# End of a layer reordered: block 0 is finished among block 1's last half rows, one piece of weights is loaded earlier, and two one-hot sets come from one comparison

## The chip, the cores and the metric

One core of a Trainium2 chip runs the whole program. It has TensorE (PE; PEld is its weight load), VectorE (DVE), ScalarE (ACT), GpSimd (POOL) and SyncE (SP, which here issues DMAs). The metric is the device time of one execution in microseconds (us), the median over runs. Less is better.

## The reference, cut to what matters

Two layers, 256 tokens, width 2048, float32. After a mixer part, each layer runs a retrieval network over 128 x 128 experts:

```python
    x = x + hybrid_mixer(rms_norm(x, norm_mix[l]), ...)
    h = rms_norm(x, norm_ffn[l])
    x = x + peer_ffn(h, peer_query[l], peer_sub_keys[l], peer_u[l], peer_v[l])
# peer_ffn: 8 heads pick 16 experts each out of 16384: idx, gate; then per token
    pre = jnp.einsum('td,thkd->thk', xb, expert_u[ib])
    act = jax.nn.gelu(pre.astype(jnp.float32), approximate=False) * gb
    return jnp.einsum('thk,thkd->td', act.astype(xb.dtype), expert_v[ib])
# rms_norm(x, g) = x * rsqrt(mean(x*x) + eps) * g, and once more at the very end
```

## The kernel before

The 256 tokens are two blocks of 128 (b = 0 and 1), one token per partition. The engines run programs of their own and meet at semaphores, so each engine's order is exactly the order in which its code is written. The change is all in the end of a layer, the sum over `expert_v`. It is computed in two ways at once:

- **Upper half of the width (columns 1024 to 2047): half rows.** Each token has 128 picks, so there are 256 half rows of 128 x 1024 (512 KB): row r is pick r % 128 of block r // 128. POOL gathers each by an indirect DMA (`fetch_v`, L1444) into one of six buffers, and DVE multiplies it by its gate and adds it into `xs` (`add_row`, L2132), which frees the buffer. Rows 0 to 23 are summed on PE instead, so DVE does 24 to 255.
- **Lower half (columns 0 to 1023): tiles.** The 16384 experts are 128 tiles of 128 experts. For each block a matrix A[b] (experts x tokens, sparse) is built, and PE multiplies it with each tile (`dense`, L967; two matmuls of 512 columns a tile and block, of which each leaves two records). SP loads the tiles (`load_tile`, L515, 512 KB each) into four buffers, each when PE has used the one before. Sums stay in PSUM banks 0 to 3. The last four tiles (TAIL) are multiplied for block 0 first, then for block 1.

A[1] is built in the **one-hot stage**: 32 steps n, each for four tokens. `make_hot(n)` on DVE writes two sets of 4 x 128 one-hot rows in `hot`: set 0 marks the low half of each picked expert's number (one comparison of 512 elements, L2119), set 1 marks the high half and is scaled by the gate (four instructions of 128 elements that compare and multiply, L2123). PE multiplies the two (`build`, L951), ACT copies the result to A[1] (L1353). After each second step DVE adds one half row, and PE multiplies one early tile for block 0. (A[0] was built earlier, with one-hots made by ACT.)

Names: `turned_picks` holds gates and the two number halves, transposed. `raw0`, `hi0` and `lo0` lie where A[0] has its columns for tiles 0 to 15, 16 to 31 and 32 to 47. A weight **piece** is 1 MB; it is loaded into `raw` or `gain`, rounded to `hi` by ACT (`round_piece`, L1060), and the rest goes to `lo` by DVE (`split_piece`, L1541). Piece 0 of the next layer is loaded after the last tile; piece 2 waits until piece 0 is split.

Then, before: after row 255 DVE splits piece 0, adds block 0's lower half from PSUM (L2182), ACT squares it for the norm (L1359), DVE normalises block 0 (L1520), adds block 1's lower half (L2190), and so on; PE transposes the normalised blocks (L575, four slabs a block), ACT and DVE take each slab as `hT_hi` (L1044) and `hT_lo` (L1529), and the projection of the next layer begins (L592). In the last layer the normalised blocks are stored instead.

Of the kernel before, what the change touches and what calls it, by code (L numbers as in the profile page):

```python
# [137 lines left out]
def trunk(nc, x, norm_mix, w_in, w_out, attn_sinks, hgrn_lb_logits, hgrn_out_norm, mlstm_conv, mlstm_i_bias,  # L138
          mlstm_f_bias, norm_ffn, peer_query, peer_sub_keys, peer_u, peer_v, norm_final, consts, out):
    with ExitStack() as ctx:  # L140
# [193 lines left out]
        x1_final = signal("x1_final", 2)  # L334
# [110 lines left out]
        def _(sp):  # L445
# [3 lines left out]

            for l in range(DEPTH):  # L450
                def load_piece(p):

                    j, q = p // 4, p % 4
                    mat, c0, n = (w_in, SLABS[j][1], SLABS[j][2]) if j < NS else (w_out, (j - NS) * 512, 512)
                    if p >= RAWS:

                        stop_until(sp, "sp", lo_ready.sem, lo_ready.upto(l, p - RAWS + 1))
                    dst = landing(p)[:, 0:QC * n].rearrange("p (c n) -> p c n", c=QC)
                    src = layer_of(mat, l)[:, q * QC * P:(q + 1) * QC * P, :].rearrange("a (c p) n -> p (a c) n", p=P)
                    m = n if j != KV else 2 * P  # L460
                    sp.dma_start(dst[:, :, 0:m], src[:, :, c0:c0 + m]).then_inc(second_loaded.sem if p == 1 else raw_loaded[p % RAWS].sem, 16)
                    if j == KV:
                        g = COLS["gates"]
                        sp.dma_start(dst[:, :, m:n], src[:, :, g:g + 2 * NH]).then_inc(raw_loaded[p % RAWS].sem, 16)


# [6 lines left out]
                stop_until(sp, "sp", tiles_used.sem, tiles_used.upto(l, 0) if l == 0 else tiles_used.upto(l - 1, 16))  # L473
                load_piece(0)
# [8 lines left out]
                if l > 0:  # L483
                    load_piece(2)
                stop_until(sp, "sp", turned.sem, turned.upto(l, 4))
                load_piece(1)
                if l == 0:
                    load_piece(2)
                stop_until(sp, "sp", gain_used.sem, gain_used.upto(l, 1))
                for p in range(3, IN_PIECES + 4):  # L490
                    load_piece(p)
# [9 lines left out]
                for p in range(IN_PIECES + 4, PIECES):  # L501
                    load_piece(p)
# [52 lines left out]
                for i in range(TILES, NKEYS):  # L555
                    load_tile(i)

# [7 lines left out]
        def _(pe):  # L565
# [51 lines left out]
            for l in range(DEPTH):  # L617
# [314 lines left out]
                def turn_picks(b):  # L932
# [4 lines left out]
                    for w, m in enumerate((pre[:, b, :], i12[:, b, 0, :], i12[:, b, 1, :])):  # L937
# [102 lines left out]
        def _(act):  # L1040
# [40 lines left out]
            for l in range(DEPTH):  # L1081
# [245 lines left out]
                def make_hot(n):  # L1327
# [3 lines left out]
                    for w, source in ((0, 2), (1, 1)):  # L1331
# [24 lines left out]
                def square_part(b, a, n, k):  # L1356
                    act.drain()
                    spare = hn[:, 1, a:a + n] if b == 1 and a < DENSE else PS[:, 4:6, :].rearrange("p r n -> p (r n)")[:, 0:n]
# [32 lines left out]
                for b in range(NB):  # L1391
                    act.wait_ge(upper_final.sem, upper_final.upto(l, b + 1))
                    square_part(b, DENSE, DENSE, 0)
# [4 lines left out]
                for o in range(2):  # L1398
                    act.wait_ge(x1_final.sem, x1_final.upto(l, o + 1))
                    a = square_part(1, 512 * o, 512, 1 + o)  # L1400
                a.then_inc(sumsq_ready.sem, 1)
# [61 lines left out]
        def _(dve):  # L1463
# [36 lines left out]
            def variance(b, stage):  # L1500
# [3 lines left out]
                dve.tensor_reduce(ss[:, cols], ssq[:, cols, 0:2 + b], AX_X, ALU.add)  # L1504
# [55 lines left out]
            for l in range(DEPTH):  # L1560
# [554 lines left out]
                def make_hot(n):  # L2115
# [72 lines left out]
                for o in range(2):  # L2188
# [3 lines left out]
                if l + 1 < DEPTH:  # L2192
                    take_mix(l + 1, range(4))
# [3 lines left out]
                if l + 1 < DEPTH:  # L2197
                    take_mix(l + 1, range(4, 8))
# [25 lines left out]
```

## Time and profile before

| | |
|---|---|
| time, median of 3 runs | 3443.8 us (3440.85 to 3444.68) |
| the profiled execution | 3447.81 us, its span 3446.0 us |
| DVE busy | 2708.8 us (79%) |
| PE busy | 2411.6 us (70%) |
| POOL busy | 1597.0 us (46%) |
| ACT busy | 841.1 us (24%) |
| DMA traffic | 1127.88 MB, mean 327 GB/s |

The shares are averages over very different stages: a layer takes about half of the span, and its last third is the stage described above. What a step costs there is read from that stretch alone. Times in the rows below are from the span's start, in us.

### The profile page before, as it was taken

What the parts mean: (1) busy time and instruction counts of PE and PEld (TensorE: products, weight loads), DVE (VectorE), ACT (ScalarE), POOL (GpSimd) and SP (SyncE); (2) the same over time, 40 slices, a digit from 0 to 9 for tenths busy, and PEclk for the clock granted to TensorE, in tenths of its full rate; (3) what the DMA queues carried; (4) which work ended last, traced back from release to release, by engine and by line L of the source; (5) the groups of instructions that cost most, each with busy time, mean ns of one, the idle gap of its engine ahead of it and who ended that gap; (6) DMA issues with size and microseconds to landing.
All of it is one profiled execution on the core that took longest, in us unless ns stands there. A gap on an engine that the chain in (4) does not pass through costs nothing.

```text
span 3446.0 us, 30242 instructions
## 1 busy us (share of the span) xinstructions
PE 2411.6 (70%) x9951; PEld 1642.8 (48%) x9951; DVE 2708.8 (79%) x3641; ACT 841.1 (24%) x1568; POOL 1597.0 (46%) x1028
## 2 busy tenths in 40 slices
PE   7999996702540089999889998966025401899997
PEld 7888785601330053444389787855013201434443
DVE  5776599998899995666667866999988999856666
ACT  4454400004780020000044554000057700200000
POOL 0000056656765625767600000566567655367775
PEclk9999998856765599999989999988567655999998
DMA  5445599999999979999945465999999999799998
GB/s 187 161 158 184 185 394 391 393 364 364 400 389 370 388 243 410 409 407 409 373 140 167 136 206 192 394 389 397 366 362 404 394 362 373 261 409 408 407 409 336
DMA packets 281982, 1127.88 MB, mean 327 GB/s; under 512 B 28952, under 2 KB 41440, under 8 KB 215264
## 3 DMA queue, kind: packets, MB, share of 16 engines
q0 software_dynamic: 147456, 805.37, 58.9%
q1 hardware_dynamic: 134368, 320.56, 25.7%
q8 instruction: 79, 1.29, 0.2%
q14 instruction: 79, 0.65, 0.1%
HBM read 1123.74 MB, written 2.10 MB: 327 GB/s over the span
## 4 chain that ended last, share of the span: by engine, by line
DVE 32%; DMA 22%; PE 22%; issue 11%; POOL 8%; DVEq 4%; ACT 1%; POOLq 0%; SPq 0%; ACTq 0%
DVE work L2066 18%; PE PS L592 18%; DMA late<-in_peer_v_dram,idx 12%; DMA work<-in_peer_u_dram,idx 6%; POOL work L1431 4%; DMA hn<-in_peer_v_dram,idx 4%; POOL late L1444 3%; DVE xs L2132 2%; DVEq L1956 2%; DVE cst L2123 2%; POOL hn L1444 1%; DVE cst L2119 1%; PE PS L951 1%; DVE gain L1957 1%; DVE gain L1958 1%
## 5 line engine op out<-in xcount | busy, mean ns | idle before, releaser
L1431 POOL DMA_INDIRECT work<-in_peer_u_dram,idx x512 | 851.1, 1662 | 1405.7 <-DVEq L2034 871.5
L2066 DVE CUSTOM_DVE_ANT_0 work<-work,hn 128x2048 f32<-128x2048 f32 x512 | 1150.7, 2288 | 69.8 <-DMA work<-in_peer_u_dram,idx 52.8
L1444 POOL DMA_INDIRECT late<-in_peer_v_dram,idx x344 | 501.0, 1457 | 287.1 <-DVEq L2133 200.5
L2132 DVE SCALAR_TENSOR_TENSOR xs<-late,pre,xs 128x1024 f32<-128x1024 f32 x312 | 400.5, 1284 | 224.3 <-DMA late<-in_peer_v_dram,idx 219.3
L938 PE MATMUL PS<-cst,pre 128*128 128x128 f32 x4 | 1.9, 475 | 580.8 <-DVEq L2113 580.8
L1444 POOL DMA_INDIRECT hn<-in_peer_v_dram,idx x168 | 244.7, 1456 | 134.2 <-DVEq L2133 89.1
L2132 DVE SCALAR_TENSOR_TENSOR xs<-hn,pre,xs 128x1024 f32<-128x1024 f32 x152 | 195.1, 1284 | 110.3 <-DMA hn<-in_peer_v_dram,idx 109.0
L938 PEld LDWEIGHTS PS<-cst,pre 128*128 128x128 f32 x4 | 0.7, 182 | 581.9 <-DVEq L2113 581.9
L592 PE MATMUL PS<-hi,hT_hi 128*128 128x512 f32 (+1 forms) x704 | 275.8, 392 | 3.1 <-DVE lo L1541 3.1
L967 PE MATMUL PS<-late 128*128 128x512 f32 x576 | 272.4, 596 | 1.1 <-DMA late<-in_peer_v_dram 1.1
L592 PE MATMUL PS<-lo,hT_hi 128*128 128x512 f32 (+1 forms) x704 | 269.6, 383 | 0.0
L592 PE MATMUL PS<-hi,hT_lo 128*128 128x512 f32 (+1 forms) x704 | 269.4, 383 | 0.0
L967 PE MATMUL PS<-late,work 128*128 128x512 f32 x512 | 246.2, 604 | 13.7 <-DMA late<-in_peer_v_dram 13.5
L967 PE MATMUL PS<-hn,work 128*128 128x512 f32 x512 | 243.4, 599 | 8.6 <-DMA hn<-in_peer_v_dram 8.6
L1060 ACT ACTIVATE hi<-raw 128x2048 fp32r<-128x2048 f32 (+1 forms) x60 | 111.2, 1854 | 532.9 <-DMA raw<-in_w_in_dram 481.6
L951 PEld LDWEIGHTS PS<-cst 128*128 128x128 f32 x1024 | 157.7, 230 | 166.6 <-ACT cst L1341 82.6
L951 PE MATMUL PS<-cst 128*128 128x128 f32 x1024 | 172.2, 322 | 92.1 <-ACT cst L1341 67.0
L967 PE MATMUL PS<-hn,late 128*128 128x512 f32 x448 | 212.2, 596 | 4.7 <-DMA hn<-in_peer_v_dram 4.7
L1541 DVE TENSOR_TENSOR lo<-raw,hi 128x2048 fp32r<-128x2048 f32 (+1 forms) x60 | 133.3, 2221 | 88.5 <-PE PS L592 68.5
L592 PE MATMUL PS<-hT_hi,hi 128*128 128x256 f32 x576 | 168.6, 293 | 19.8 <-DVE lo L1897 15.1
L1541 DVE TENSOR_TENSOR lo<-gain,hi 128x2048 fp32r<-128x2048 f32 (+1 forms) x58 | 128.6, 2217 | 59.1 <-PE PS L592 43.8
L967 PEld LDWEIGHTS PS<-late 128*128 128x128 f32 x576 | 107.7, 192 | 125.1 <-issue 122.3
(328 smaller groups left out, 4278.2 us busy)
## 6 DMA issues: line engine op xcount, KB each, us to landing
late<-in_peer_v_dram SPq DMA_DIRECT2D x160, 512.0 KB
hn<-in_peer_v_dram SPq DMA_DIRECT2D x128, 512.0 KB
raw<-in_w_in_dram SPq DMA_DIRECT2D x40, 1024.0 KB, 5.0
gain<-in_w_in_dram SPq DMA_DIRECT2D x38, 1024.0 KB, 5.0
raw<-in_w_out_dram SPq DMA_DIRECT2D x16, 1024.0 KB, 5.2
gain<-in_w_out_dram SPq DMA_DIRECT2D x16, 1024.0 KB, 5.2
work<-in_peer_query_dram SPq DMA_DIRECT2D x16, 512.0 KB, 7.1
query_raw<-in_peer_query_dram SPq DMA_DIRECT2D x8, 1024.0 KB, 10.7
```

Of the source, the lines that this page charges most:

```text
L592: mm = pe.matmul(dst, left[a], right[b], start=(first and i == 0), stop=(last and i == 2))
L951: mm = pe.matmul(PS[:, 6 + n % 2, u * NKEYS:(u + 1) * NKEYS], hot[:, n % 2, 0, u, :], hot[:, n % 2, 1, u, :], start=True, stop=True)
L967: mm = pe.matmul(PS[:, 2 * b + o, :], A[b][:, i, :], vtile[slot][:, o * 512:(o + 1) * 512], start=(i == 0), stop=(i == NKEYS - 1))
L1060: act.activation(hi[p % HIS][:, 0:width(p)].bitcast(F32R), landing(p)[:, 0:width(p)], ACT.Copy).then_inc(hi_ready.sem, 1)
L1431: pool.indirect_dma_start(out=urow[r % URING], out_offset=None, in_=experts, in_offset=bass.IndirectOffsetOnAxis(ap=idx[:, b, k:k + 1], ax ...
L1444: pool.indirect_dma_start(out=vrow[r % VRING], out_offset=None, in_=halves_v, in_offset=bass.IndirectOffsetOnAxis(ap=idx[:, b, k:k + 1], a ...
L1541: dve.tensor_tensor(lo[p % LOS][:, 0:width(p)].bitcast(F32R), landing(p)[:, 0:width(p)], hi[p % HIS][:, 0:width(p)], ALU.subtract).then_in ...
L1956: dve.drain()
L1957: dve.max_index(idx[:, 0:8], vals[:, 0:8], src)
L2066: dve.tensor_tensor_reduce(u, u, hn[:, b, :], 1.0, 0.0, ALU.mult, ALU.add, pre[:, b, r % PICKS:r % PICKS + 1]).then_inc(u_free.sem, 1)
L2123: d = dve.tensor_scalar(hot[:, n % 2, 1, u, :], const("iota"), turned_picks[:, 1, t:t + 1], turned_picks[:, 0, t:t + 1], ALU.is_equal, ALU ...
L2132: dve.scalar_tensor_tensor(out=x, in0=vrow[r % VRING], scalar=pre[:, b, k:k + 1], in1=x, op0=ALU.mult, op1=ALU.add)
```

## The change

1. `make_hot`: both sets come from one comparison of 2 x 4 x 128 = 1024 elements, then a drain, then one multiplication of 512 elements that scales set 1. The picks' halves are transposed in the other order, so that sets and sources match.
2. The half rows: after row 249 DVE adds block 0's lower half; rows 250 and 251; block 0's variance; block 1's lower half (in one instruction of 1024 instead of two of 512); block 0 is normalised; rows 252 to 255; then block 1's variance and norm, and then all eight slabs of `hT_lo`. ACT squares block 1's upper half last, and takes all eight slabs after block 1's square root.
3. Piece 0 of the next layer is loaded by SP after tile 64, and split by DVE after row 208 (V_ROWS - 48). Piece 2 is so no longer held back by the split.

```diff
@@ SP
+                    if l + 1 < DEPTH and i == NKEYS // 2:
+                        load_piece(l + 1, 0)
@@ make_hot (DVE)
-                    dve.tensor_tensor(hot[:, n % 2, 0], bc(const("iota").unsqueeze(1), [P, BATCH, NKEYS]),
-                                      bc(turned_picks[:, 2, ts].unsqueeze(2), [P, BATCH, NKEYS]), ALU.is_equal)
-                    for u in range(BATCH):
-                        t = BATCH * n + u
-                        d = dve.tensor_scalar(hot[:, n % 2, 1, u, :], const("iota"), turned_picks[:, 1, t:t + 1], turned_picks[:, 0, t:t + 1],
-                                              ALU.is_equal, ALU.mult)
-                    d.then_inc(hot1_ready.sem, 1)
+                    k4 = [P, 2, BATCH, NKEYS]
+                    dve.tensor_tensor(hot[:, n % 2], bc(const("iota").unsqueeze(1).unsqueeze(1), k4),
+                                      bc(turned_picks[:, 1:3, ts].unsqueeze(3), k4), ALU.is_equal)
+                    dve.drain()
+                    dve.tensor_tensor(hot[:, n % 2, 1], hot[:, n % 2, 1], bc(turned_picks[:, 0, ts].unsqueeze(2), [P, BATCH, NKEYS]), ALU.mult
+                                      ).then_inc(hot1_ready.sem, 1)
@@ the end of a layer (DVE)
-                for r in range(SUMMED + NHOT // 2 + 1, V_ROWS):
+                for r in range(SUMMED + NHOT // 2 + 1, V_ROWS - 6):
                     add_row(r)
-                if l + 1 < DEPTH:
-                    split_piece(l + 1, 0)
+                    if l + 1 < DEPTH and r == V_ROWS - 48:
+                        split_piece(l + 1, 0)
...
                 dve.drain().then_inc(x0_final.sem, 1)
+                add_row(V_ROWS - 6)
+                add_row(V_ROWS - 5)
                 variance(0, sumsq_ready.upto(l, 2))
+                dve.wait_ge(tiles_used.sem, tiles_used.upto(l, NKEYS))
+                dve.tensor_tensor(xs[:, 1, 0:DENSE], xs[:, 1, 0:DENSE], bank(2, 2), ALU.add).then_inc(x1_final.sem, 1)
                 invert(0, std_ready.upto(l, 2))
                 normalise(l + 1, 0)
-                dve.wait_ge(tiles_used.sem, tiles_used.upto(l, NKEYS))
-                for o in range(2):
-                    r = xs[:, 1, o * 512:(o + 1) * 512]
-                    dve.tensor_tensor(r, r, bank(2 + o), ALU.add).then_inc(x1_final.sem, 1)
-                dve.drain()
-                if l + 1 < DEPTH:
-                    take_mix(l + 1, range(4))
+                for r in range(V_ROWS - 4, V_ROWS):
+                    add_row(r)
                 variance(1, sumsq_ready.upto(l, 3))
                 invert(1, std_ready.upto(l, 3))
                 normalise(l + 1, 1)
                 if l + 1 < DEPTH:
-                    take_mix(l + 1, range(4, 8))
+                    take_mix(l + 1, range(8))
                     split_piece(l + 1, 1)
```

DVE's order in the one-hot stage, first steps. `cst` is where `hot` lies, `qp_odd` is `turned_picks`, `xs<-late` a half row. Before:

```order
L2132 SCALAR_TENSOR_TENSOR xs<-late,pre,xs 128x1024
L2119 TENSOR_TENSOR cst<-cst,qp_odd 128x512
L2123 TENSOR_SCALAR cst<-cst,qp_odd 128x128 x4
L2119 TENSOR_TENSOR cst<-cst,qp_odd 128x512
L2123 TENSOR_SCALAR cst<-cst,qp_odd 128x128 x4
L2132 SCALAR_TENSOR_TENSOR xs<-late,pre,xs 128x1024
```

And now:

```order
L2129 SCALAR_TENSOR_TENSOR xs<-late,pre,xs 128x1024
L2118 TENSOR_TENSOR cst<-cst,qp_odd 128x1024
L2121 TENSOR_TENSOR cst<-cst,qp_odd 128x512
L2118 TENSOR_TENSOR cst<-cst,qp_odd 128x1024
L2121 TENSOR_TENSOR cst<-cst,qp_odd 128x512
L2129 SCALAR_TENSOR_TENSOR xs<-late,pre,xs 128x1024
```

A step has two instructions in place of five, the first of them twice as long.

DVE's order where the first layer ends (the L1529 rows are the slabs). Before:

```order
L2132 SCALAR_TENSOR_TENSOR xs<-late,pre,xs 128x1024 x4
L1541 TENSOR_TENSOR lo<-raw,hi 128x2048
L2180 TENSOR_SCALAR layer_base<-layer_base 128x2
L2182 TENSOR_TENSOR xs<-xs,PS 128x1024
L1504 TENSOR_REDUCE ss<-ssq 128x1
L1506 TENSOR_SCALAR ss<-ss 128x1
L1512 RECIPROCAL rstd<-rms 128x1
L1520 SCALAR_TENSOR_TENSOR hn<-xs,rstd,gain 128x1024 x2
L2190 TENSOR_TENSOR xs<-xs,PS 128x512 x2
L1529 TENSOR_TENSOR hT_lo<-PS,hT_hi 128x4x128 x4
```

And now:

```order
L2179 TENSOR_TENSOR xs<-xs,PS 128x1024
L2129 SCALAR_TENSOR_TENSOR xs<-hn,pre,xs 128x1024 x2
L1502 TENSOR_REDUCE ss<-ssq 128x1
L1504 TENSOR_SCALAR ss<-ss 128x1
L2185 TENSOR_TENSOR xs<-xs,PS 128x1024
L1510 RECIPROCAL rstd<-rms 128x1
L1518 SCALAR_TENSOR_TENSOR hn<-xs,rstd,gain 128x1024 x2
L2129 SCALAR_TENSOR_TENSOR xs<-late,pre,xs 128x1024 x4
L1502 TENSOR_REDUCE ss<-ssq 128x1
L1504 TENSOR_SCALAR ss<-ss 128x1
L1510 RECIPROCAL rstd<-rms 128x1
L1518 SCALAR_TENSOR_TENSOR hn<-xs,rstd,gain 128x512 x4
```

Six rows now stand behind block 0's and block 1's lower halves, four of them behind block 0's norm as well.

SP's order around tile 64 of the first layer, now (before, only the tiles stood here, and the raw piece stood between the last tile and the load of `cst`):

```order
L514 DMA hn<-in_peer_v_dram 128x1024 x2
L514 DMA late<-in_peer_v_dram 128x1024
L460 DMA raw<-in_w_in_dram 128x4x512
L514 DMA late<-in_peer_v_dram 128x1024
L514 DMA hn<-in_peer_v_dram 128x1024 x2
```

One piece of 1 MB stands among the tiles of 512 KB.

## Rows read from the trace of the kernel before

**Rows 1.** Busy time by stretch, both one-hot stages, the tiles behind the first.

```profile
core 0: us, PE busy (x) PEld busy (x) DVE busy (x) ACT busy (x) POOL busy (x), PEclk, DMA share, GB/s
1208.00:1274.60 66.60, 57.47 (x290) 36.54 (x289) 64.82 (x155) 17.38 (x30) 13.12 (x14) 1.00 0.68 225
...
1290.00:1690.00 400.00, 391.59 (x907) 170.94 (x906) 245.01 (x192) 0.00 (x0) 276.17 (x190) 1.00 1.03 409
...
2913.00:2988.00 75.00, 63.16 (x307) 41.05 (x308) 72.88 (x175) 18.39 (x31) 15.01 (x16) 0.94 0.70 232
```

**Rows 2.** Timeline of DVE, one-hot stage: start, length, what, [idle before].

```profile
1201.05 0.68 DVE L2119 TENSOR_TENSOR cst<-cst,qp_odd 128x512 f32<-128x512 f32 x1
1201.65 1.10 DVE L2123 TENSOR_SCALAR cst<-cst,qp_odd 128x128 f32<-128x128 f32 x4
1202.68 1.27 DVE L2132 SCALAR_TENSOR_TENSOR xs<-late,pre,xs 128x1024 f32<-128x1024 f32 x1
1204.07 0.69 DVE L2119 TENSOR_TENSOR cst<-cst,qp_odd 128x512 f32<-128x512 f32 x1
```

**Rows 3.** Timeline of PE, one-hot stage.

```profile
1216.92 1.16 PE L951 MATMUL PS<-cst 128*128 128x128 f32 x8 [0.46 <-DVE cst L2123]
1217.91 1.88 PE L967 MATMUL PS<-late 128*128 128x512 f32 x4
```

**Rows 4.** Groups of DVE instructions by shape: count, busy us, mean ns.

```profile
L2123 DVE TENSOR_SCALAR cst<-cst,qp_odd 128x128 f32<-128x128 f32 x256 | 72.2, 367 | 0.0
L1772 DVE TENSOR_TENSOR work<-work,rinv 128x1024 f32<-128x1024 f32 x12 | 14.7, 1225 | 1.2 <-issue 0.4
```

**Rows 5.** Timeline of DVE: a comparison, a drain, a multiplication elsewhere.

```profile
1001.59 0.69 DVE L2019 TENSOR_TENSOR gain<-gain,cst 128x512 f32<-128x512 f32 x1
1002.36 0.69 DVE L2022 TENSOR_TENSOR gain<-gain 128x512 f32<-128x512 f32 x1
```

**Rows 6.** Timeline of PE right behind the one-hot stage.

```profile
1281.55 3.78 PE L967 MATMUL PS<-late,work 128*128 128x512 f32 x4 [3.12 <-DMA late<-in_peer_v_dram]
```

**Rows 7.** Timeline of DVE where the first layer ends.

```profile
1707.30 1.28 DVE L2132 SCALAR_TENSOR_TENSOR xs<-late,pre,xs 128x1024 f32<-128x1024 f32 x1 [1.52 <-DMA late<-in_peer_v_dram,idx]
...
1719.06 1.28 DVE L2132 SCALAR_TENSOR_TENSOR xs<-late,pre,xs 128x1024 f32<-128x1024 f32 x1 [0.49 <-DMA late<-in_peer_v_dram,idx]
1720.56 2.29 DVE L1541 TENSOR_TENSOR lo<-raw,hi 128x2048 fp32r<-128x2048 f32 x1 [0.22 <-issue]
...
1726.25 2.48 DVE L1520 SCALAR_TENSOR_TENSOR hn<-xs,rstd,gain 128x1024 f32<-128x1024 f32 x2
...
1734.72 2.74 DVE L1520 SCALAR_TENSOR_TENSOR hn<-xs,rstd,gain 128x512 f32<-128x512 f32 x4
...
1739.94 0.69 DVE L1529 TENSOR_TENSOR hT_lo<-PS,hT_hi 128x512 fp32r<-128x512 f32 x1 [0.16 <-ACT hT_hi L1044]
```

**Rows 8.** Timeline of PE there.

```profile
1700.24 3.30 PE L967 MATMUL PS<-hn,late 128*128 128x512 f32 x4 [1.94 <-DMA hn<-in_peer_v_dram]
...
1707.19 3.60 PE L967 MATMUL PS<-hn,work 128*128 128x512 f32 x8
...
1735.62 3.65 PE L575 MATMUL PS<-cst,hn 128*128 128x128 f32 x16 [4.30 <-DVE hn L1520]
```

**Rows 9.** Timeline of SP's DMA issues there.

```profile
1693.58 0.38 SPq L461 DMA_DIRECT2D raw<-in_w_in_dram  x1
```

**Rows 10.** Timeline of DVE at the end of the program.

```profile
3422.23 2.69 DVE L2132 SCALAR_TENSOR_TENSOR xs<-hn,pre,xs 128x1024 f32<-128x1024 f32 x2
...
3439.26 0.16 DVE L1504 TENSOR_REDUCE ss<-ssq 128x1 f32<-128x3 f32 x1 [1.03 <-ACT hn L1359]
...
3440.15 2.74 DVE L1520 SCALAR_TENSOR_TENSOR hn<-xs,rstd,gain 128x512 f32<-128x512 f32 x4
```

**Rows 11.** Timeline of ACT there: one square.

```profile
3432.47 1.03 ACT L1359 ACTIVATE PS<-xs 128x1024 f32<-128x1024 f32 x1 [0.26 <-DVEq L2183]
```

**Rows 12.** Timeline of PE at the end of the program, last tiles.

```profile
3421.41 3.60 PE L967 MATMUL PS<-hn,work 128*128 128x512 f32 x8
```

More of the change, by code:

```diff
@@ L333, in trunk @@
         x0_final = signal("x0_final", 1)
-        x1_final = signal("x1_final", 2)
+        x1_final = signal("x1_final", 1)
         sumsq_ready = signal("sumsq_ready", 3, start=NB)
@@ L448, in _, with load_piece @@
             sp.dma_start(xs[:, 0, :], x[0, 0:P, :]).then_inc(x_loaded[0].sem, 16)
-            for l in range(DEPTH):
[L451 to L464, printed above, removed]
+            def load_piece(l, p):
+                j, q = p // 4, p % 4
+                mat, c0, n = (w_in, SLABS[j][1], SLABS[j][2]) if j < NS else (w_out, (j - NS) * 512, 512)
+                if p >= RAWS:
+                    stop_until(sp, "sp", lo_ready.sem, lo_ready.upto(l, p - RAWS + 1))
+                dst = landing(p)[:, 0:QC * n].rearrange("p (c n) -> p c n", c=QC)
+                src = layer_of(mat, l)[:, q * QC * P:(q + 1) * QC * P, :].rearrange("a (c p) n -> p (a c) n", p=P)
+                m = n if j != KV else 2 * P
+                sp.dma_start(dst[:, :, 0:m], src[:, :, c0:c0 + m]).then_inc(second_loaded.sem if p == 1 else raw_loaded[p % RAWS].sem, 16)
+                if j == KV:
+                    g = COLS["gates"]
+                    sp.dma_start(dst[:, :, m:n], src[:, :, g:g + 2 * NH]).then_inc(raw_loaded[p % RAWS].sem, 16)
+            for l in range(DEPTH):
                 if l == 0:
@@ L471, in _ @@
                     sp.dma_start(xs[:, 1, :], x[0, P:2 * P, :]).then_inc(x_loaded[1].sem, 16)
-                stop_until(sp, "sp", tiles_used.sem, tiles_used.upto(l, 0) if l == 0 else tiles_used.upto(l - 1, 16))
-                load_piece(0)
+                if l == 0:
+                    load_piece(l, 0)
                 sp.dma_start(cst[:, KEPT:NCONST], consts[:, KEPT:]).then_inc(consts_loaded.sem, 16)
@@ L483, in _ @@
                 if l > 0:
-                    load_piece(2)
+                    load_piece(l, 2)
                 stop_until(sp, "sp", turned.sem, turned.upto(l, 4))
-                load_piece(1)
+                load_piece(l, 1)
                 if l == 0:
-                    load_piece(2)
+                    load_piece(l, 2)
                 stop_until(sp, "sp", gain_used.sem, gain_used.upto(l, 1))
                 for p in range(3, IN_PIECES + 4):
-                    load_piece(p)
+                    load_piece(l, p)
                 stop_until(sp, "sp", mixed.sem, mixed.upto(l, 2))
@@ L501, in _ @@
                 for p in range(IN_PIECES + 4, PIECES):
-                    load_piece(p)
+                    load_piece(l, p)
                     if p % 2 == 1 and p < IN_PIECES + 4 + 2 * QP:
@@ L936, in turn_picks @@
                         pe.wait_ge(evicted.sem, evicted.upto(l, NHOT))
-                    for w, m in enumerate((pre[:, b, :], i12[:, b, 0, :], i12[:, b, 1, :])):
+                    for w, m in enumerate((pre[:, b, :], i12[:, b, 1, :], i12[:, b, 0, :])):
                         t = pe.transpose(PS[:, 7, w * P:(w + 1) * P], m, ident)
@@ L1330, in make_hot @@
                         act.wait_ge(built.sem, built.upto(l, n - 1))
-                    for w, source in ((0, 2), (1, 1)):
+                    for w, source in ((0, 1), (1, 2)):
                         for u in range(BATCH):
@@ L1357, in square_part @@
                     act.drain()
-                    spare = hn[:, 1, a:a + n] if b == 1 and a < DENSE else PS[:, 4:6, :].rearrange("p r n -> p (r n)")[:, 0:n]
+                    spare = hn[:, 1, a:a + n] if b == 1 else PS[:, 4:6, :].rearrange("p r n -> p (r n)")[:, 0:n]
                     return act.activation(spare, xs[:, b, a:a + n], ACT.Square,
@@ L1390, in _ @@
                     round_piece(l + 1, 0)
-                for b in range(NB):
-                    act.wait_ge(upper_final.sem, upper_final.upto(l, b + 1))
-                    square_part(b, DENSE, DENSE, 0)
+                act.wait_ge(upper_final.sem, upper_final.upto(l, 1))
+                square_part(0, DENSE, DENSE, 0)
                 act.wait_ge(x0_final.sem, x0_final.upto(l, 1))
@@ L1397, in _ @@
                 act.activation(rms[:, 0:1], ss[:, 0:1], ACT.Sqrt).then_inc(std_ready.sem, 1)
-                for o in range(2):
-                    act.wait_ge(x1_final.sem, x1_final.upto(l, o + 1))
-                    a = square_part(1, 512 * o, 512, 1 + o)
-                a.then_inc(sumsq_ready.sem, 1)
-                if l + 1 < DEPTH:
-                    take_mix(l + 1, range(4))
+                act.wait_ge(x1_final.sem, x1_final.upto(l, 1))
+                square_part(1, 0, DENSE, 0)
+                act.wait_ge(upper_final.sem, upper_final.upto(l, 2))
+                square_part(1, DENSE, DENSE, 1).then_inc(sumsq_ready.sem, 1)
                 act.wait_ge(var_ready.sem, var_ready.upto(l, 3))
@@ L1503, in variance @@
                 cols = slice(b, b + 1)
-                dve.tensor_reduce(ss[:, cols], ssq[:, cols, 0:2 + b], AX_X, ALU.add)
+                dve.tensor_reduce(ss[:, cols], ssq[:, cols, 0:2], AX_X, ALU.add)
                 dve.drain()
@@ L2197, in _ @@
                 if l + 1 < DEPTH:
-                    take_mix(l + 1, range(4, 8))
+                    take_mix(l + 1, range(8))
                     split_piece(l + 1, 1)
```

3 lines of the change are left out of this document (removed).

## The prediction

> **What bounds the kernel now.** I read the end of a layer in three views. First busy time by stretch [rows 1]. In the one-hot stage DVE is busy 64.82 of 66.60 us while the DMA engines have a share of 0.70 and PE has 57.47: DVE sets the pace, in both layers (72.88 of 75 us in the second). In the tiles behind it (400 us) the DMA engines are full, 1.03 at 409 GB/s; PE is nearly full too, 391.59; DVE has only 245.01 us of work. So work added to DVE costs time in the first stretch and nearly nothing in the second, and bytes cost time in the second.
>
> Then the timeline of one pair of steps [rows 2]: comparison at 1201.05, the four small ones at 1201.65, the half row at 1202.68, the next comparison at 1204.07. A step is 1202.68 - 1201.05 = 1.63 us, the half row 1.39, a pair of steps 2 x 1.63 + 1.39 = 4.65 (4.70 with the start of a pair). 32 steps and 16 half rows make 75 us, the stage's length. PE waits for DVE in it, 0.46 us before a build [rows 3].
>
> Last the end of the layer, as one chain across engines: the last half row ends at 1720.34, the split of piece 0, block 0's norm, block 1's norm, slabs, and the projection can start when the last slab is done at 1739.94 + 0.69 = 1740.6 [rows 7]. PE was through with the tiles at 1710.8 [rows 8].
>
> **Part 1: the one-hot sets.** A comparison of 1024 elements isn't in this trace, but two-input instructions of that size are, broadcast inputs too, 1.225 us in the mean [rows 4]. Behind it comes a drain: elsewhere a comparison of 0.69 us at 1001.59 and the multiplication that needs it at 1002.36 are 0.77 apart, so the drain leaves a gap of 0.08 [rows 5]. Without a drain the next instruction starts before the end of the one before: 0.60 after a comparison of 512 elements [rows 2]; I take that for the multiplication. New step: 1.225 + 0.08 + 0.60 = 1.905 us; old step 1.63. Each costs 0.275 more, 64 of them 17.6 us, and all of it is on the path: nothing else ends later than DVE there, and each transfer or matmul behind the stage starts that much later. Bounds: if the gap of the drain were no more than the overlap without one, the step is 1.225 - 0.08 + 0.60 = 1.745, 0.11 more, 7 us in all; if both instructions took their full length and 0.19 between them, 1.225 + 0.19 + 0.68 = 2.1, 0.47 more, 30 us. The middle value has the nearest row, one with the same two operations.
>
> PE gets its operands later by the same amounts and stays behind DVE: a pair costs it two builds and one tile, some 0.99 + 0.99 + 1.72 = 3.7 us [rows 3], against 5.2 now.
>
> The Trainium skill, VectorE: DVE Perf Modes, section Rules for kernel authors, says to make the number of instructions small, because each pays for emptying the pipe. Two in place of five would then be a gain; the rival "lengths" below says how much. The trace speaks against it here: four of them take 1.10 us from start to end [rows 2] though their mean length is 367 ns [rows 4], so they overlap, and the 512 elements added cost more.
>
> **Part 2: the end of a layer.** The order decides it, so I run the chain anew from the end of row 249. Before, that is 1707.30 + 1.28 = 1708.6 [rows 7] (rows 250 to 255 stand behind it, six). Block 0's product is done at 1703.5, block 1's at 1710.8 [rows 8], so neither new wait of DVE is held: it needs them at 1708.6 and 1713.5. The first-layer end then runs: add 1.2 with drain, 1709.9; rows 250 and 251, whose data limited them before, until 1713.1; variance 0.4; add of block 1, 1714.8 (1.2); reciprocal 0.2; norm of block 0 2.5 [rows 7], 1717.5; four half rows at 1.4 each [rows 2], 1723.1. Their data was there: the last row could start at 1719.06 before. Then ACT squares the upper half, 1.03 and about 0.2 for its sum [rows 11], 1724.4; from the sum to the start of the norm is 3440.15 - 3439.26 = 0.9 [rows 10], so block 1's norm starts at 1725.2 where it started at 1734.72: 9.5 earlier. Some of that goes back. The slabs of block 0 are now taken behind the norm on DVE, and the four transposes of block 1 need their banks: norm until 1728.0, first slab 1728.7, four transposes 3.65 [rows 8] until 1732.3, ACT and DVE for the last slab 0.6 and 0.7, 1733.7. Before: 1740.6. Gain 6.9 us. The gain holds the split of piece 0 (2.29), which leaves this chain for row 208, a stretch where DVE waits 155 of 400 us; the rows' buffers should cover it, at most 2.3 are paid there. Behind this chain the projection is bound as before.
>
> **Part 3: piece 0 among the tiles.** Before, it was issued at 1693.58 [rows 9], when the last tiles were on their way. Now it goes among full DMA engines: 1.05 MB at 409 GB/s is 2.6 us by which the half rows fall behind. That would be paid back at the end of the stretch, but there piece 2, no longer held, takes its place, also 1.05 MB. So +2.6. Bounds: 0 if the last rows aren't held by bandwidth (their buffers hold six), and 2.6 plus one stall of PE of up to 3 us, if tile 65 behind the piece comes too late; PE has 5 us of room before DVE asks for its sums.
>
> **The end of the program.** The same chain without pieces and slabs: row 249 ends at 3422.1 [rows 10]; 1.3 for the add, 2.8 for two rows, 0.4, 1.2 for block 1's add (its product is done at 3425.0, needed at 3426.6 [rows 12]), 0.2, 2.5, four rows 5.6, square 1.3, 0.9: norm of block 1 at 3438.3, before 3440.15. Gain 1.8. It is less than in the first layer since there is no split to take out, and rows 250 to 255 came closely there.
>
> **The sum** is 17.6 - 6.9 + 2.6 - 1.8 = +11.5 us. From the profiled 3447.8 that makes 3459.3; the median of the runs shown lies 4.0 below the profiled execution, so I forecast 3455.3.
>
> **The rivals.**
> - *The stage costs little.* If the drain hides in the overlap (the lower bound, +7) and the half rows aren't held by bandwidth at the end (0 in place of 2.6), the sum is 7 - 6.9 - 1.8 = -2: 3442, within 0.2%. For it: DVE's instructions do overlap [rows 2]. Against it: the pair in rows 5. 15 in 100, with all other ways to end within 0.2%.
> - *Lengths add (faster).* If a step costs the sum of its instructions' lengths, the old one is 0.68 + 4 x 0.367 = 2.15, the new one 1.225 + 0.69 = 1.92, and the stage gains 0.23 x 64 = 15 us; with the ends -21, 3423. It decides once the new step is under 1.62: then the stage adds nothing, and the ends (-6.1) carry the change to 0.2%. That is also what the skill's rule above would give. Against it: the old step measures 1.63, not 2.15, and the new one can't be less than its 1536 elements, 1.22 + 0.5. 6 in 100.
> - *PE's clock falls in the stage (far slower).* PE has 0.46 us pauses there at a granted clock of 1.00 [rows 1, 3], the higher level (2.4 GHz). After a pause of 3.12 us the next four matmuls took 3.78 us where 1.88 is usual, the lower level (1.2 GHz) [rows 6, 3]. Pauses would grow to about 1 us. If the clock fell, a pair would take PE 7.4 us, more than DVE's 5.2: +2.2 x 32 = 70 us more, 3525. The pauses stay far under the one of rows 6: 4 in 100.
> - *Tiles or rows stall behind the piece and the split:* up to 5 us more, 3460, 8 in 100, in the range.
>
> **How the numbers follow.** Forecast 67 in 100, within about 3449 to 3462. Faster by over 0.2% (6.9 us, about what a measurement can tell): 0.07. Within: 0.16. Slower: 0.77. The range reaches down into the first rival, 3445, and up by half of the stage's upper bound, 3465; outside are the other half, the fast case and the clock.
>
> **What would show it.** One-hot stage: a comparison of about 1.22, the multiplication 1.3 behind it, pairs 5.2 apart, stage 84 us. End of the first layer: block 1's norm some 9.5 us closer to row 249's start than the 27.4 of before, last slab 6.9 closer; no idle of DVE in front of either new wait. Row 249 later than the stage explains: the piece. I am wrong if the step is under 1.83 us (then the sum is below 0.2%), or if DVE waits for `dense_done`.

## The result and the profile after

| | before | changed |
|---|---|---|
| time, median of 10 runs each | 3445.3 us (3440.9 to 3452.8) | 3460.1 us (3455.5 to 3464.8) |
| ratio to before | | 1.0040 (95% interval 1.0031 to 1.0050) |
| the profiled execution | 3447.8 us | 3462.4 us, its span 3460.5 us |

The change makes the kernel slower by 14.8 us, 10.7 to 17.2 by the interval of the ratio. A second set of five runs, on another occasion, gave 1.0035 (1.0021 to 1.0048).

Busy time by stretch of the changed kernel, the columns as in [rows 1]: the whole first one-hot stage, and the tiles behind it.

```profile
1199.20:1281.10 81.90, 62.88 (x308) 40.47 (x308) 77.72 (x79) 18.44 (x31) 21.16 (x16) 0.97 0.61 207
...
1298.00:1698.00 400.00, 387.90 (x893) 169.15 (x892) 245.99 (x192) 3.06 (x3) 270.85 (x190) 1.00 1.03 409
```

Before, the stage (from the first comparison to the first half row behind the last step) ran from 1199.41 to 1273.21, 73.8 us:

```profile
1199.41 0.69 DVE L2119 TENSOR_TENSOR cst<-cst,qp_odd 128x512 f32<-128x512 f32 x1 [0.19 <-issue]
...
1205.76 0.67 DVE L2119 TENSOR_TENSOR cst<-cst,qp_odd 128x512 f32<-128x512 f32 x1
...
1273.21 2.68 DVE L2132 SCALAR_TENSOR_TENSOR xs<-hn,pre,xs 128x1024 f32<-128x1024 f32 x2
```

It now takes 81.9. With the last half row in it, as the prediction counts, that is 75.2 and 83.3 us. DVE is still busy for nearly all of it, with 79 instructions where there were 175, and PE has the same 63 us of work, at a mean clock of 0.97. In the tiles the DMA engines are as full as before [rows 1].

DVE's timeline in the stage, to be read beside [rows 2]:

```profile
1201.13 1.22 DVE L2118 TENSOR_TENSOR cst<-cst,qp_odd 128x1024 f32<-128x1024 f32 x1
1202.43 0.69 DVE L2121 TENSOR_TENSOR cst<-cst,qp_odd 128x512 f32<-128x512 f32 x1
1203.04 1.28 DVE L2129 SCALAR_TENSOR_TENSOR xs<-late,pre,xs 128x1024 f32<-128x1024 f32 x1
1204.43 1.23 DVE L2118 TENSOR_TENSOR cst<-cst,qp_odd 128x1024 f32<-128x1024 f32 x1
```

The comparison is 1.22 long, the drain leaves a gap of 0.08, and 0.61 after the multiplication's start the next instruction starts: 1.91 a step. (A drain makes the next DVE instruction wait until the one in front is through; without it the next one starts 0.08 before that one's end, as behind the multiplication.)

DVE's timeline where the first layer ends, beside [rows 7]. Row 249 starts at 1718.12; block 0's add, two rows, the variance, block 1's add, block 0's norm and four rows stand behind it:

```profile
1718.12 1.28 DVE L2129 SCALAR_TENSOR_TENSOR xs<-late,pre,xs 128x1024 f32<-128x1024 f32 x1 [0.29 <-DMA late<-in_peer_v_dram,idx]
1719.52 0.17 DVE L2177 TENSOR_SCALAR layer_base<-layer_base 128x2 f32<-128x2 f32 x1
1719.60 1.21 DVE L2179 TENSOR_TENSOR xs<-xs,PS 128x1024 f32<-128x1024 f32 x1
1720.93 2.69 DVE L2129 SCALAR_TENSOR_TENSOR xs<-hn,pre,xs 128x1024 f32<-128x1024 f32 x2
...
1724.05 1.21 DVE L2185 TENSOR_TENSOR xs<-xs,PS 128x1024 f32<-128x1024 f32 x1
...
1725.41 2.48 DVE L1518 SCALAR_TENSOR_TENSOR hn<-xs,rstd,gain 128x1024 f32<-128x1024 f32 x2
1727.81 5.49 DVE L2129 SCALAR_TENSOR_TENSOR xs<-late,pre,xs 128x1024 f32<-128x1024 f32 x4
1734.69 0.15 DVE L1502 TENSOR_REDUCE ss<-ssq 128x1 f32<-128x2 f32 x1 [1.39 <-ACT hn L1360]
...
1735.59 2.74 DVE L1518 SCALAR_TENSOR_TENSOR hn<-xs,rstd,gain 128x512 f32<-128x512 f32 x4
...
1743.56 0.69 DVE L1527 TENSOR_TENSOR hT_lo<-PS,hT_hi 128x512 fp32r<-128x512 f32 x1 [0.16 <-ACT hT_hi L1045]
```

No idle time stands in front of either add: the two new waits hold nobody in this execution. The only idle time of over 0.3 us behind row 249 is the 1.39 us for ACT's last square. From the end of row 249 to the last slab it takes 1744.25 - 1719.40 = 24.9 us where it took 1740.63 - 1708.58 = 32.1. And PE's timeline in the middle of the tiles shows what was not there before:

```profile
1495.29 1.88 PE L968 MATMUL PS<-late,work 128*128 128x512 f32 x4
1501.03 3.46 PE L968 MATMUL PS<-late 128*128 128x512 f32 x4 [3.86 <-DMA late<-in_peer_v_dram]
```

That is the tile behind the piece, and four matmuls at the lower clock after the pause. SP had issued the piece at 1483.91.

### The profile page after: what moved, and what is told of

Read it like the earlier page. It is cut to its first block, busy times and chain, and to the rows that moved or that the text cites. A ratio compares the mean times of both kernels' runs of the same rounds, so it can differ in the third digit from the quotient of the medians.

```text
span 3460.5 us, 30102 instructions
## 1 busy us (share of the span) xinstructions
PE 2411.0 (70%) x9951; PEld 1641.5 (47%) x9951; DVE 2722.0 (79%) x3447; ACT 840.4 (24%) x1564; POOL 1609.4 (47%) x1028
## 3 DMA queue, kind: packets, MB, share of 16 engines
q8 instruction: 79, 1.29, 0.2%
## 4 chain that ended last, share of the span: by engine, by line
DVE 31%; DMA 23%; PE 22%; issue 11%; POOL 7%; DVEq 4%; ACT 1%; POOLq 0%; SPq 0%; ACTq 0%
PE PS L593 18%; DVE work L2064 17%; DMA hn<-in_peer_v_dram,idx 8%; DMA work<-in_peer_u_dram,idx 7%; DMA late<-in_peer_v_dram,idx 7%; POOL work L1429 4%; DVE xs L2129 3%; POOL late L1442 3%; DVEq L1954 2%; DVE cst L2121 1%; DVE cst L2118 1%; DVEq L2120 1%; DVE gain L1955 1%; POOL hn L1442 1%; PE PS L952 1%
## 5 line engine op out<-in xcount | busy, mean ns | idle before, releaser
L1429 POOL DMA_INDIRECT work<-in_peer_u_dram,idx x512 | 864.8, 1689 | 1393.0 <-DVEq L2032 861.1
```

The source lines that it names most:

```text
L1429: pool.indirect_dma_start(out=urow[r % URING], out_offset=None, in_=experts, in_offset=bass.IndirectOffsetOnAxis(ap=idx[:, b, k:k + 1], ax ...
```

## The experiments

All kernels are compared below by four stretches, cut from DVE's timeline of each profiled execution: the first one-hot stage; from its end to the last slab (the first end); from there to the second one-hot stage; and from the second stage's end to the start of block 1's norm (the last end). The ends of row 249 and of PE's last product are given from the end of the first stage. Each line is one execution.

```
                               stage  row249  PE done  first end  between  stage 2  last end
before                          73.8   435.4    437.6      467.4   1174.2     73.8     451.5
changed                         81.9   438.3    440.7      463.1   1178.6     81.9     449.9
changed, again                  81.9   435.6    442.6      462.9   1173.8     82.0     448.3
part 1 alone                    82.0   437.5    435.0      467.7   1171.3     82.3     452.9
parts 2 and 3 alone             73.8   440.2    440.1      465.0   1173.5     73.8     450.2
part 3 alone                    73.8   438.0    440.6      467.7   1171.4     73.8     450.7
two comparisons                 84.5   437.0    441.6      461.8   1170.9     84.1     450.6
2 and 3, piece 2 held           73.8   439.9    438.2      464.8   1170.2     73.8     448.6
2 and 3, all loads held         73.8   436.1    437.1      460.9   1172.0     73.8     450.1
part 2 alone                    73.8   436.4    433.9      462.0   1171.5     73.8     449.0
gates on ACT                    65.0   437.6    445.4      465.6   1170.3     64.8     450.9
gates on ACT, all held          63.6   436.3    445.0      465.2   1177.2     63.9     452.7
gates on ACT, part 2, held      65.0   434.4    437.8      462.3   1169.4     64.9     453.5
```

The stage is the same to 0.1 us in most kernels with the same code in it; the exceptions are 0.4 us in part 1 alone and 1.4 us between the kernels with the gates on ACT (63.6 and 65.0). The stretch between scatters by 9 us, with no order by what was changed. Row 249 scatters too: the two executions of the changed kernel are 2.7 us apart in it, so a difference of 2 to 3 us between two lines shows nothing by itself.

A closer measure of what delays the last rows is the time from the end of row 242 to the end of row 249, in the first layer, where weights and constants of the next layer are loaded, and in the second, where nothing is:

```
                               layer 1  layer 2  difference
before                           15.9     12.8      3.1
changed                          16.0     13.0      3.0
changed, again                   14.7     11.0      3.7
part 1 alone                     16.3     12.6      3.7
parts 2 and 3 alone              15.5     12.9      2.6
part 3 alone                     16.8     12.6      4.2
two comparisons                  16.1     12.7      3.4
2 and 3, piece 2 held            15.7     11.9      3.7
2 and 3, all loads held          12.8     13.2     -0.4
part 2 alone                     16.1     12.3      3.8
gates on ACT                     15.8     14.2      1.6
gates on ACT, all held           15.3     14.9      0.4
gates on ACT, part 2, held       14.4     14.1      0.4
```

**Part 1 alone.** The kernel before with the new `make_hot` and the exchanged halves of the picks:

```diff
-        dve.tensor_tensor(hot[:, n % 2, 0], ..., ALU.is_equal)
-        for u in range(BATCH):
-            d = dve.tensor_scalar(hot[:, n % 2, 1, u, :], ..., ALU.is_equal, ALU.mult)
+        dve.tensor_tensor(hot[:, n % 2], ..., ALU.is_equal)
+        dve.drain()
+        dve.tensor_tensor(hot[:, n % 2, 1], hot[:, n % 2, 1], ..., ALU.mult)
```

> The kernel before with part 1 alone (both one-hot sets by one comparison). Theory: every step of the one-hot stage costs DVE about 0.25 us more and all of it reaches the end: 64 steps, +16 to +17 us, nothing else changes. Rival (the stage is partly hidden, the change lost its time elsewhere, in the new order of the ends): +5 to +10 us. Rival (lengths add): -15 us.

Measured: 3459.7 us beside 3447.5, ratio 1.0037 (1.0023 to 1.0052), +12 us (8 to 18). The stages grow by 8.2 and 8.5 us; the first end is that of before (467.7 beside 467.4), the last one 1.4 longer. The stretches speak for the theory; the time, 8 to 18, holds the first rival's 10 as well. What part 1 costs can be read a second way, from the changed kernel beside parts 2 and 3 alone (1.0040 and 1.0035 beside the 0.9988 of the next run): 16 to 18 us. "Lengths add" falls, its sign is wrong.

**Parts 2 and 3 alone.** The changed kernel with the old `make_hot`.

> The changed kernel with the old one-hot instructions: parts 2 and 3 alone. Theory: -7.2 and -1.8 for the two ends, +2.9 for the piece among full DMA engines: -6 us, 3439. Rival (the new order disturbs the gathers of the second layer, where the changed kernel's trace is 4.4 us longer than before): -2 us, and the second layer's stretch from its first projection to its one-hot stage is again about 4 us longer.

Measured: 3442.4 us, ratio 0.9988 (0.9979 to 0.9997), -5 us (1 to 7). Both stretches at the ends are shorter, and the stretch between is 1173.5, as before: the gathers of the second layer aren't disturbed by the new order, that rival falls. The gain is 5 where 6 was expected, and the interval holds the rival's 2 too: it is the stretch that decides. The 1178.6 of the changed kernel's trace was one execution's.

**Part 3 alone.** The kernel before, with piece 0 loaded after tile 64 and split after row 208:

```diff
+                    if l + 1 < DEPTH and i == NKEYS // 2:
+                        load_piece(l + 1, 0)
...
+                    if l + 1 < DEPTH and r == V_ROWS - 48:
+                        split_piece(l + 1, 0)
```

> The kernel before with part 3 alone: piece 0 loaded after tile 64 and split after row 208. Theory: the half rows fall 2.6 to 2.9 us behind, since piece 2 takes the place of piece 0 at the end, and the split (2.3) leaves the chain: +0.5 us. Rival (the load costs nothing): -2.3 us. Rival (PE stalls behind the piece and that reaches the end): +3 us.

Measured: 3448.0 us, ratio 1.0002 (0.9994 to 1.0011). The first end takes 467.7 where it took 467.4: row 249 ends 2.6 us later, which is as much as the split saved (though no more than row 249's own scatter). The time, from -2 to +4, excludes none of the rivals; the traces show that PE does stall and that nobody waits for it. PE's waits in the middle of the tiles (who waited for whom: us, times, the longest):

```profile
PE PS L969 <- DMA late<-in_peer_v_dram: 3.4, 1, 3.4
```

And before, in all of the tiles (1300 to 1690), where no single wait is over 0.6:

```profile
PE PS L967 <- DMA late<-in_peer_v_dram: 2.9, 5, 0.6
PE PS L967 <- DMA hn<-in_peer_v_dram: 2.3, 4, 0.6
```

PE is done 3.0 us later than before (440.6), but the rows end later still, and nobody waits for it in this kernel.

**Two comparisons in place of one.**

```diff
-        dve.tensor_tensor(hot[:, n % 2], ..., ALU.is_equal)
+        for w in range(2):
+            dve.tensor_tensor(hot[:, n % 2, w], ..., ALU.is_equal)
```

> The changed kernel with its comparison of 1024 elements split into two of 512, so three instructions a step in place of two, same elements. Theory (instructions without a drain between them overlap, elements decide): +0.08 us a step, +4 to +5 us on the changed kernel. Rival (each instruction pays its fixed part in full): 0.16 us a step, +10 us.

Measured: 3461.7 us beside 3447.5, ratio 1.0043 (1.0030 to 1.0056). The time alone can't tell 2 us from 5, the stage can: 84.5 and 84.1 us, 2.6 and 2.2 more, 0.08 and 0.07 a step, half of what instructions in full would cost: +4.8 us in both stages, as the theory had it. DVE's timeline shows why:

```profile
1228.78 1.29 DVE L2119 TENSOR_TENSOR cst<-cst,qp_odd 128x512 f32<-128x512 f32 x2
1230.15 0.69 DVE L2122 TENSOR_TENSOR cst<-cst,qp_odd 128x512 f32<-128x512 f32 x1
```

Two comparisons of 0.69 end 1.29 after the first starts. One more instruction of this kind costs 0.07 to 0.08, not 0.16.

**The changed kernel again.**

> The changed kernel once more, beside the others on one chip. Theory: +10 to +12 us by the sum of the stretches of its traces (stage +16.2, first end -4.3, last end -1.6). Rival (something outside these stretches is slower as well, about 4 us in the second layer): +15 us, and the stretch from the last slab to the second one-hot stage is again near 1178.6 us.

Measured: 3459.5 us beside 3446.1, +13.5 us (7 to 17). The stretch between is 1173.8, so the 1178.6 of the first execution isn't a fixed part of the change. What this execution shows and the first didn't is a wait of DVE, in front of block 1's add:

```profile
1715.18 1.21 DVE L2179 TENSOR_TENSOR xs<-xs,PS 128x1024 f32<-128x1024 f32 x1
1716.96 2.69 DVE L2129 SCALAR_TENSOR_TENSOR xs<-hn,pre,xs 128x1024 f32<-128x1024 f32 x2 [0.56 <-issue]
...
1722.01 1.22 DVE L2185 TENSOR_TENSOR xs<-xs,PS 128x1024 f32<-128x1024 f32 x1 [1.85 <-PE PS L968]
```

Row 249 came 2.7 us earlier than in the first execution (435.6), and the last slab at the same place (462.9): PE, 5 us later than before, is now the one that ends last.

**Piece 2 held back.** Parts 2 and 3 alone, and:

```diff
                 if l > 0:
+                    stop_until(sp, "sp", x0_final.sem, x0_final.upto(l - 1, 1))
                     load_piece(l, 2)
```

> Parts 2 and 3 alone, and piece 2 of the next layer held back until block 0's lower half is added. Theory: piece 2 at the end of the first layer costs what piece 0 among the tiles adds, so holding it lets the half rows catch up: row 249 about 2 us earlier, -2 us on parts 2 and 3 alone, about -7 us on the kernel before. Rival (the last rows are held by their own latency, not by bandwidth): 0.

Measured: 3442.4 us, ratio 0.9988 (0.9979 to 0.9997), as without the hold (also 0.9988): -4 us where 7 was expected. Row 249 is at 439.9 where it was at 440.2, and the last seven rows still take 3.7 us more than in the second layer: piece 2 isn't what delays them. In this run it is issued at 1712.62, behind row 249's end at 1711.02. What stands right behind the last tiles in SP's queue are the constants:

```profile
1694.00 0.45 SPq L474 DMA_DIRECT2D cst<-consts_dram  x1
```

**Constants, small loads and piece 2 held back.**

```diff
                 if l == 0:
                     load_piece(l, 0)
+                else:
+                    stop_until(sp, "sp", x0_final.sem, x0_final.upto(l - 1, 1))
                 sp.dma_start(cst[:, KEPT:NCONST], ...)
```

> As the one before, with the constants (1 MB) and the small loads held back too. Theory: row 249 up to 4 us earlier than in parts 2 and 3 alone, then DVE waits for PE's sums of block 0 or block 1, which limits the gain to 3 to 4 us: about -9 us on the kernel before. Rival (latency): 0, or worse, if the constants then come too late for the projection.

Measured: 3439.0 us, ratio 0.9980 (0.9971 to 0.9989), -7 us where 9 was expected. Row 249 comes at 436.1, 4.1 earlier than in parts 2 and 3 alone, and the first end is 4.1 shorter, 460.9. Not all of that is the hold: row 209, long before any held load is issued, already ends 1.7 earlier (357.2 beside 358.9). But the last seven rows take 12.8 us in place of 15.5, as in the second layer, and that holds for all three kernels with this hold: their first layer takes 0.4 less to 0.4 more than their second, the other ten 1.6 to 4.2 more. So the constants and small loads, issued ahead of piece 2, delay the last rows by some 3 us. Which of them does it was not tested. That it is simply a megabyte there is doubtful: the last run below has piece 0 in that place, and its rows aren't late (0.4).

**Part 2 alone.** The new order with the old one-hots; piece 0 loaded after the last tile as before, and split in DVE's pause behind row 255:

```diff
                 for r in range(V_ROWS - 4, V_ROWS):
                     add_row(r)
+                if l + 1 < DEPTH:
+                    split_piece(l + 1, 0)
                 variance(1, sumsq_ready.upto(l, 3))
```

> Part 2 alone: new order of the half rows with the old one-hots; piece 0 is loaded after the last tile as before, and split after row 255, where DVE otherwise waits 1.4 us for ACT. Theory: no stall of PE in the middle of the tiles (3.4 to 3.9 us in every kernel with the piece at tile 64), row 249 about 2.6 us earlier than with the piece among the tiles, the split costs 0.9 of its 2.3: the stretch from the stage's end to the last slab is about 461 us where it is 465.0 with parts 2 and 3 and 467.4 before; -8 us on the kernel before in all. Rival (the piece was better among the tiles): 465 or more, -5 us or less.

Measured: 3442.6 us beside 3448.0, ratio 0.9982 (0.9971 to 0.9993), -5 us (2 to 10) where 8 was expected. PE is done at 433.9, and it has no wait of over 1 us in the middle of the tiles: without the piece there the stall is gone. The first end is 462.0, 3.0 less than in parts 2 and 3 alone, but other kernels with the piece among the tiles have 461.8 to 463.1, and the time can't tell 0.9982 from 0.9988. Whether the piece is better in one place or the other isn't shown. DVE's timeline shows what the split costs in the pause:

```profile
1720.94 5.49 DVE L2128 SCALAR_TENSOR_TENSOR xs<-late,pre,xs 128x1024 f32<-128x1024 f32 x4
1726.64 2.29 DVE L1537 TENSOR_TENSOR lo<-raw,hi 128x2048 fp32r<-128x2048 f32 x1 [0.21 <-issue]
1728.85 0.15 DVE L1500 TENSOR_REDUCE ss<-ssq 128x1 f32<-128x2 f32 x1
```

**The gates multiplied by ACT.** The changed kernel, DVE's drain and multiplication taken out, and on ACT ahead of each copy of a finished set to A[1]:

```diff
+                def scale_hot(n):
+                    act.wait_ge(hot_marked.sem, hot_marked.upto(l, n + 1))
+                    for u in range(BATCH):
+                        t = BATCH * n + u
+                        a = act.activation(hot[:, n % 2, 1, u, :], hot[:, n % 2, 1, u, :], ACT.Copy, scale=turned_picks[:, 0, t:t + 1])
+                    a.then_inc(hot1_ready.sem, 1)
```

> The changed kernel with the multiplication by the gates moved from DVE to ACT, which has 18.7 us of work in the 83.5 us of the stage: four instructions of 128 elements, 1.28 us for four in the rows of block 0's one-hots. Theory: a pair of steps then takes DVE 2 x 1.14 + 1.39 = 3.7 us, PE 3.7, ACT 3.4; some 3.8 to 4.1 in all, in place of 5.2: the stage falls from 82 to 61 to 66 us, -32 to -42 us on the changed kernel, 3418 to 3428. Rival (the hand-overs DVE to ACT to PE through two buffers set the pace): a step of 1.2 + 1.3 + 1.0 us and three hand-overs for two buffers, some 1.9 to 2.0 a step, a pair of 4 to 4.4, 64 to 70 us. Rival (PE's clock falls with its pauses): the stage is longer than 82 us.

Measured: 3429.4 us beside 3446.1, ratio 0.9952 (0.9938 to 0.9965): 16.7 us faster than the kernel before, 30 faster than the change, a little under the 32 to 42 expected. The stage's busy times (columns as in [rows 1]) and DVE's timeline in it:

```profile
1198.70:1263.70 65.00, 59.09 (x300) 40.95 (x300) 56.67 (x47) 52.69 (x153) 21.68 (x16) 0.93 0.78 256
```

```profile
1236.81 1.23 DVE L2130 TENSOR_TENSOR cst<-cst,qp_odd 128x1024 f32<-128x1024 f32 x1 [0.19 <-PE PS L953]
1238.46 1.23 DVE L2130 TENSOR_TENSOR cst<-cst,qp_odd 128x1024 f32<-128x1024 f32 x1 [0.42 <-PE PS L953]
1239.60 1.28 DVE L2138 SCALAR_TENSOR_TENSOR xs<-hn,pre,xs 128x1024 f32<-128x1024 f32 x1
```

DVE now waits for PE to give a buffer back, 0.19 and 0.42 us: a pair of steps takes 65.0 / 16 = 4.06 us, above each engine's own work (PE 3.7, DVE 3.5, ACT 3.3). These waits are what the rival named, the hand-overs through two buffers; the length itself decides nothing, since 65 us lies in both ranges. PE's clock didn't fall: the granted clock is 1.00 from 8.6 us behind the stage's start to its end.

The two stages are 17 us shorter each, 34 in all. Part of that isn't in the time, since the first end is 465.6 where the change has 463.1 and 462.9. There DVE waits for PE's sums in front of both adds:

```profile
1702.21 1.22 DVE L2188 TENSOR_TENSOR xs<-xs,PS 128x1024 f32<-128x1024 f32 x1 [0.56 <-PE PS L969]
...
1709.15 1.22 DVE L2194 TENSOR_TENSOR xs<-xs,PS 128x1024 f32<-128x1024 f32 x1 [2.40 <-PE PS L969]
```

In the last end, too, it waits 1.16 us in front of block 1's add.

**Gates on ACT, and all loads held.**

> The changed kernel with the gates multiplied by ACT and with constants, small loads and piece 2 held back until block 0's lower half is added. Theory: -16.7 us of the first and another -3 us of the second: 3426 beside a kernel before of 3446. Rival (with the shorter stage PE ends last behind the piece, and DVE waits for it whatever the loads do): no better than with the gates on ACT alone, 3429, and DVE idle in front of block 1's add.

Measured: 3430.3 us beside 3448.0, ratio 0.9942 (0.9928 to 0.9955), -18 us by the medians (15 to 25 by the ratio), in which both 17 and 20 lie. The first end is no better (465.2 beside 465.6), and DVE waits twice for PE, as it does without the hold. So the rival holds in the first end:

```profile
1702.46 1.22 DVE L2190 TENSOR_TENSOR xs<-xs,PS 128x1024 f32<-128x1024 f32 x1 [1.59 <-PE PS L971]
...
1709.33 1.22 DVE L2196 TENSOR_TENSOR xs<-xs,PS 128x1024 f32<-128x1024 f32 x1 [2.33 <-PE PS L971]
```

**Gates on ACT, part 2 alone, constants and small loads held.**

> Part 2 alone as in the one before, with the gates multiplied by ACT, and the constants and small loads held back. Theory: stage 65 us, the stretch to the last slab some 459 to 461: 3423 beside a kernel before of 3446, the best of all. Rival: as the kernel with gates on ACT, 3429.

Measured: 3426.4 us beside 3448.0, ratio 0.9923 (0.9907 to 0.9939), the lowest median of all, 22 us below the kernel before (21 to 32 by the ratio), where 23 was expected; its interval overlaps those of the two other kernels with the gates on ACT. PE is done at 437.8 in place of 445.0, and the first end takes 462.3, 1.3 over the range expected. The last end, 453.5, is the longest of all: DVE waits 2.15 us for PE in front of block 1's add there, though nothing is loaded in that layer's end.

## Why the prediction was right, point by point

- **The time: in the range, above the forecast.** 3460.1 us where 3455.3 was forecast. Of the 4.8, 1.5 is the kernel before (3445.3 in ten runs, 3443.8 in the three known) and 3.3 the change (+14.8 for +11.5).
- **The sign and the cause: right.** The one-hot stage costs more than the new ends give back. Part 1 alone costs about 12 us (the stages say 8.2 and 8.5), the other two alone gain about 5. Beside part 1 the gain of the ends is seen in the stretches only: 1.0040 and 1.0035 for the whole change, 1.0037 for part 1.
- **Part 1's size: close.** 17.6 us forecast, 16.2 measured (81.9 - 73.8, twice). The new step was worked out as 1.905 and takes 1.91. The old one was the mis-sized term: 1.63 was taken for both steps of a pair, but the first step behind a half row takes 1.69 (the 4.70 of the pair, which the prediction named, holds it). The comparison's length and the drain's gap came out as in [rows 4, 5]. The drain is most of the loss: with the gates on ACT the same comparison has no drain behind it, and the half row starts 1.14 after it (1238.46, 1239.60), where the multiplication started 1.30 after it (1201.13, 1202.43). That is 0.16 of the 0.25 us that a step grew by; the rest, 0.09, is 512 more elements less three instructions.
- **The first end: right in sum.** From row 249 to the last slab the forecast was a gain of 6.9, measured 7.2. The loss of the rows was put at 2.6: row 249 came at 437.8 in the mean of five executions with the piece at tile 64, the other loads as in the change and DVE making the sets (435.6 to 440.2), and at 436.4 in the three without the piece or held loads (435.4 to 437.5). That is 1.4, less than the 2.7 between two executions of one kernel: 2.6 is neither confirmed nor refuted, and that the whole comes out to 0.1 below is partly luck. The whole stretch fell from 467.6 (before and part 1 alone) to 463.2 (four with parts 2 and 3), 4.4, where 4.3 was forecast.
- **A reason in it: wrong.** The prediction had piece 2 take piece 0's place at the end and so keep the rows from catching up. Holding piece 2 alone leaves the last seven rows 3.7 us slower than in the second layer; with the constants and small loads held too the difference is gone. These loads stood behind the last tiles before the change as well, where the difference is 3.1, so they are no loss of the change.
- **PE's stall: put too low, and its room too high.** A stall of up to 3 us behind the piece was a bound only, and tiles or rows that stall had 8 in 100. It comes in all nine executions with the piece there, 3.4 to 4.4 us, and the four matmuls behind it take 2.7 to 3.8 us in place of 1.88 (granted clock 0.56 in those of the changed kernel, 1501.0 to 1504.3). The 5 us of room that the prediction gives PE are those in front of block 0's add (1703.5, needed at 1708.6). In front of block 1's, by the prediction's own times, there are 1713.5 - 1710.8 = 2.7 us. In one of two executions of the change DVE did wait there, 1.85 us.
- **The last end: 1.8 forecast,** 2.2 measured (451.7 in the mean of the three kernels with the old order, 449.5 in the seven executions with the new one and DVE making the sets, 448.3 to 450.6).
- **The clock: the rival fell,** the stage's mean clock is 0.97 (0.96 before), with pauses of PE of up to 0.75 us once it had begun (about 1 was foreseen), and with two comparisons it is 0.96 with 0.82.
- **The sum.** +11.5 forecast; the stretches, averaged over kernels, make 16.2 - 4.4 - 2.2 = +9.6; the runs say +14.8 and +13.5, with intervals from 10.7 to 17.2 and from 7 to 17. The parts alone make 12 - 5 = +7, with some 5 and 3 us of doubt. The profiled execution of the change has 4.4 us more in the stretch between, which other kernels with the same code don't show. Whether the 4 us between the stretches and the runs are more than scatter stays open.

## What to carry to other kernels

Fewer instructions aren't less time where the ones removed overlap each other: count start to start, count elements, and count a drain that the new form needs (0.16 of the 0.25 us here). Before one engine's work in a stage is made smaller or larger, look for an engine with room in the same stage: here ACT had 18 us of work in 82, and moving the multiplication there took 30 us off the changed kernel, where the whole reordering of the ends gave 5 on the kernel before. When a stage gets shorter, look at once for who ends last behind it: here it was PE. A transfer put among full DMA engines was paid here by PE, which needed the next tile on the same queue, once, 3.4 to 4.4 us; it costs nothing in the time only as long as nobody waits for PE. And compare the same stretch in a layer that lacks the suspected load: that settled what the scatter between executions hid.

## What the runs showed of the hardware

- Four DVE instructions of 128 elements with a pointer scalar, mean length 0.37 us, take 1.10 us together [rows 2, 4]; a second comparison of 512 elements adds 0.07 to 0.08 over the same elements in one instruction. A drain between dependent instructions leaves 0.08 between them, where the next instruction starts 0.08 before the end without one: 1.30 and 1.14 us from a comparison of 1024 elements to what follows it.
- Behind one 1 MB load in SP's queue, the tile of 512 KB that was issued next came 3.4 to 4.4 us too late for PE, which reads from a ring of four such buffers, in nine of nine executions; the four without it have no wait of over 0.6 us there. After that pause four matmuls took 3.46 us in place of 1.88 in the changed kernel.
- With 1.2 MB of constants and small loads issued right behind the last tiles, the last seven gathered rows took 1.6 to 4.2 us longer than without (ten executions), with these loads held 0.4 less to 0.4 more (three).
- Ten executions of one program span 9 us (changed) and 12 us (before) here, 17 span 20. One execution of each kernel differs by up to 9 us in the stretch between the first end and the second one-hot stage, and by 0.1 us in a one-hot stage of the same code, with two exceptions (0.4 and 1.4 us).
